# Transposed retention projections, and the retention state's product in three rounded passes

### Which function is being tuned?

```python
def retention_chunk(state, q, k, v, log_g):
    ...
    scores = jnp.einsum('bthd,bshd->bhts', q, k) * decay[None]
    inner = jnp.einsum('bhts,bshe->bthe', scores, v)
    q_decay = jnp.exp((i[:, None] + 1.0) * log_g[None, :])
    cross = jnp.einsum('bthd,bhde->bthe', q * q_decay[None, :, :, None], state)
    k_decay = jnp.exp((t - 1.0 - i)[:, None] * log_g[None, :])
    new_state = jnp.exp(t * log_g)[None, :, None, None] * state + jnp.einsum('bshd,bshe->bhde', k * k_decay[None, :, :, None], v)
    return new_state, inner + cross

def odd_layer_prompt(x, g_mix, w_in, w_out):
    bsz, seq, _ = x.shape
    q, k, v, g = split_ret(rmsnorm(x, g_mix) @ w_in, bsz, seq)
    ...
    state, o = lax.scan(step, state0, (to_chunks(q), to_chunks(k), to_chunks(v)))
    o = o.swapaxes(0, 1).reshape(bsz, seq, R_HEADS, R_VAL_DIM)
    return ret_output(x, o, g, w_out), state.astype(x.dtype)
...
    q = (rmsnorm(x, g) @ w_q).reshape(bsz, t, X_HEADS, X_HEAD_DIM)
    s = jnp.einsum('bthd,bmhd->bhtm', q.astype(F32), mem_k.astype(F32)) * (X_HEAD_DIM ** -0.5)
...
    y_prompt = rmsnorm(xp, norm_final)
    y_sample = rmsnorm(xs, norm_final)
```

### Which lines change?

Projection A now has the weights as the stationary operand and writes queries and keys transposed, unscaled, straight into `qkT`; only the keys are transposed back (two transposes per row tile, not four), and the norm's scale of the rows moves into the scores, the decayed keys and the group norm. The product of queries and state is made of three rounded passes; VectorE splits the state behind each update and the queries behind the second one. In the cross queries the last group begins with the 64 rows' tile, and the last mean of the final norm is taken ahead of the scaling of the tile before. The diff, cut:

```diff
-CROSS = ["S0", "S1", "qs", "pT0", "SS0", "K3", "PV0", "K4", "S2", "SS1", "pT1", "K5", "PV1", "K6", "S3", "pT2", "SS2", "K7",
+CROSS = ["qs", "S0", "S1", "pT0", "SS0", "K3", "PV0", "K4", "S2", "SS1", "pT1", "K5", "PV1", "K6", "S3", "pT2", "SS2", "K7",
          "PV2", "SS3", "pT3"]
...
 
-RB_POINTS = [(2 + 4 * c, f"T{c}") for c in range(NT)] + [(5 + 4 * c, f"ST{c}") for c in range(NT)] + [(18, "T4"), (22, "ST4")]
+RB_POINTS = [(4 + 4 * c, f"T{c}") for c in range(NT)] + [(5 + 4 * c, f"ST{c}") for c in range(NT)] + [(18, "T4"), (22, "ST4")]
 W_STEPS = (3, 8, 10, 12, 26, 28, 30, 36)
...
         weights(s + "q", 1)
-        plan.add(s, acc_uses("acc", ALL))
+        plan.add(s, [(("acc", t), t, t != NT - 1) for t in ALL])
         plan.add(s, [("kT0", 5, True), ("kT1", 6, True)] + [(f"K{p}{m}", 5 + m, True) for p in range(3) for m in range(2)])
...
         kdec_lo = c.take(2, RK)
+        c = Carve(R2r, c.at - 2 * RK - 4 * RK)
+        q_hi, q_lo = c.take(2, P), c.take(2, P)
+        state_hi = R2r[:, 5 * D:5 * D + 2 * RV].rearrange("p (m n) -> p m n", n=RV)
+        state_lo = R1r[:, 0:4 * CW].rearrange("p (m a n) -> p m a n", m=2, n=CW)
 
...
         cross_norm = sem("cross_norm")
+        split_state = sem("split_state")
         v_hi, mix_hi, mix_ready, vx_ready = sem("v_hi"), sem("mix_hi"), sem("mix_ready"), sem("vx_ready")
...
 
-            def gemm_heads(L, stage, between):
+            def gemm_heads(L, stage, between, tag="acc", i=0, ends=ALL):
 
...
                     hi, lo = whi[:, slot], wlo[:, slot]
-                    for n in ALL:
-                        between(PT * g + n)
+                    for place, n in enumerate(ends if g == GPC - 1 else ALL):
+                        between(PT * g + place)
                         if g == 0:
-                            pe.wait_ge(*is_free(stage, ("acc", n)))
+                            pe.wait_ge(*is_free(stage, (tag, n), i))
                         head = slice(n * P, (n + 1) * P)
...
                                 mm = pe.matmul(bank[n][:, :], xs[:, k, :], lo[:, kk, :], start=False, stop=last)
-                        if n == NT:
+                        if place == NT:
                             mm.then_inc(w_used, 1)
...
 
-                gemm_heads(Lin(plan.groups[st + "q"]), st, between=key_step)
+                gemm_heads(Lin(plan.groups[st + "q"]), st, between=key_step, ends=LAST)
                 for name in CROSS:
...
 
-            gemm(Lin(base), "retA", "acc", between=ret_first)
+            gemm_heads(Lin(base), "retA", ret_first)
 
...
                     r = rows(c)
-                    if c == NT:
-                        wait_apart()
+                    if c < NT:
+                        for n in range(2):
+                            mm = tp(bk[:, n * P:(n + 1) * P], qkT[:, 2 + n, c * P:(c + 1) * P])
+                        mm.then_inc(FULL(stage, name), 1)
+                        return
+                    wait_apart()
                     for n in range(4):
...
                     r = rows(c)
-                    pe.wait_ge(*is_drained(stage, f"T{c}", i))
+                    if c == NT:
+                        pe.wait_ge(*is_drained(stage, f"T{c}", i))
                     for k in range(2):
...
                     if c:
-                        pe.wait_ge(*is_drained(stage, f"U{c - 1}1", i))
+                        pe.wait_ge(split_state, 3 * h + c)
                         for k in range(2):
-                            mm = pe.matmul(bk[:, :], qkT[:, k, c * P:(c + 1) * P], rstate[:, k], start=False, stop=(k == 1))
+                            low, out = state_lo[:, k, :, 0:RK], bk[:, :].rearrange("p (a n) -> p a n", n=RK)
+                            pe.matmul(bk[:, :], q_hi[:, k], state_hi[:, k], start=False, stop=False)
+                            pe.matmul(out, q_hi[:, k], low, start=False, stop=False)
+                            mm = pe.matmul(bk[:, :], q_lo[:, k], state_hi[:, k], start=False, stop=(k == 1))
                 elif kind == "U":
...
                 gemm(Lin(base + 2 * GPC, 3 * GPC, h), "ret", "C", h, between=lambda step: retention_steps(RC_POINTS, "ret", h, h, step))
-                gemm(Lin(base + 3 * GPC, 3 * GPC, h), "ret", "A", h, between=lambda step: retention_steps(RA_POINTS, "ret", h, h, step))
+                gemm_heads(Lin(base + 3 * GPC, 3 * GPC, h), "ret", lambda step: retention_steps(RA_POINTS, "ret", h, h, step), "A", h)
             h = RH - 1
...
                     bk = bank_of(stage, (("A" if stage != "retA" else "acc"), t))
-                    copy(QK[:, t], bk[:, :], scale=scale_of(t)).then_inc(FREE(stage, (("A" if stage != "retA" else "acc"), t)), 1)
+                    copy(qkT[:, t, 0:SEQ], bk[:, :]).then_inc(FREE(stage, (("A" if stage != "retA" else "acc"), t)), 1)
 
...
                     bk = bank_of(stage, name)
-                    copy(qkT[:, :, c * P:c * P + r], bk[:, 0:4 * r].rearrange("p (a n) -> p a n", n=r)).then_inc(FREE(stage, name), 1)
+                    if c < NT:
+                        copy(QK[:, c, RK:2 * RK], bk[:, 0:RK]).then_inc(FREE(stage, name), 1)
+                    else:
+                        copy(qkT[:, :, SEQ:SEQ + NS], bk[:, 0:4 * r].rearrange("p (a n) -> p a n", n=r)).then_inc(FREE(stage, name), 1)
 
...
                     act.drain()
-                if j:
+                if 0 < j < NT:
                     finish(j - 1)
...
                 act.activation(stat[0:r, 16 + t:17 + t], stat[0:r, 8 + t:9 + t], ACT.Sqrt).then_inc(std_ready, 1)
+            finish(NT - 1)
             finish(NT)
...
                 do(v.memset(cqz, 0.0))
-                for h in (2, 3):
-                    v.wait_ge(*is_full(st, ("acc", h)))
-                    v.tensor_copy(cqT[:, h, 0:SEQ], bank[h][:, :]).then_inc(FREE(st, ("acc", h)), 1)
+                v.wait_ge(*is_full(st, ("acc", NT)))
+                sample_sum(qs_s[0:NS, :], bank[NT], FREE(st, ("acc", NT)))
+                v.wait_ge(*is_full(st, ("acc", 2)))
+                v.tensor_copy(cqT[:, 2, 0:SEQ], bank[2][:, :]).then_inc(FREE(st, ("acc", 2)), 1)
+                v.wait_ge(w_used, Lin(plan.groups[st + "q"]).at(GPC))
+                v.tensor_copy(cqT[:, 3, 0:SEQ], bank[3][:, :]).then_inc(FREE(st, ("acc", 3)), 1)
                 neg(0)
-                v.wait_ge(w_used, Lin(plan.groups[st + "q"]).at(GPC))
-                sample_sum(qs_s[0:NS, :], bank[NT], FREE(st, ("acc", NT)))
                 for name in CROSS_DVE:
...
             rms_scales(plan.st["n1"], 47, 5)
+            do(v.tensor_tensor(stat[:, 28:32], stat[:, 90:94], stat[:, 90:94], ALU.mult))
             v.wait_ge(x_saved, 80)
...
                     if c < NT:
-                        do(v.tensor_tensor(score, bk[:, 0:P], dec, ALU.mult))
+                        do(v.scalar_tensor_tensor(score, bk[:, 0:P], scale_of(c), dec, ALU.mult, ALU.mult))
                         do(v.tensor_scalar(S_hi[:, c], score, 1.0, None, ALU.mult))
...
 
-            def decayed_keys(h, c):
-                keys, scale = QK[:, c, RK:2 * RK], kd[:, bass.ds(h, 1)]
+            def decayed_keys(stage, i, c):
+                v.wait_ge(*is_drained(stage, f"T{c}", i))
+                keys, scale = QK[:, c, RK:2 * RK], stat[:, 24 + c:25 + c]
                 do(v.tensor_scalar(kdec[:, c % 2], keys, scale, None, ALU.mult))
...
                 own, sam = bass.ds(h, 1), bass.ds(h + RH, 1)
-                do(v.tensor_scalar(stat[:, 51:55], stat[:, 65:73:2], qd2[:, own], EPS, ALU.mult, ALU.add))
+                do(v.tensor_tensor(stat[:, 51:55], stat[:, 65:73:2], stat[:, 28:32], ALU.mult))
+                do(v.tensor_scalar(stat[:, 51:55], stat[:, 51:55], qd2[:, own], EPS, ALU.mult, ALU.add))
                 do(v.tensor_scalar(stat[0:NS, 55:56], stat[0:NS, 73:74], qd2[0:NS, sam], EPS, ALU.mult, ALU.add).then_inc(var_ready, 1))
...
                 newton(stat[:, 80:85], stat[:, 51:56], stat[:, 74:79], stat[:, 56:61])
-                do(v.tensor_scalar(stat[:, 80:84], stat[:, 80:84], qd[:, own], None, ALU.mult))
+                do(v.scalar_tensor_tensor(stat[:, 80:84], stat[:, 80:84], qd[:, own], stat[:, 90:94], ALU.mult, ALU.mult))
                 do(v.tensor_scalar(stat[0:NS, 84:85], stat[0:NS, 84:85], qd[0:NS, sam], None, ALU.mult))
...
                            .then_inc(FREE(stage, name), 1))
+                    if c + 1 < NT:
+                        do(v.tensor_scalar(state_hi[:, m], rstate[:, m], 1.0, None, ALU.mult))
+                        do(v.tensor_tensor(state_lo[:, m, :, 0:RK], rstate[:, m].rearrange("p (a n) -> p a n", n=RK),
+                                           state_hi[:, m].rearrange("p (a n) -> p a n", n=RK).bitcast(F32), ALU.subtract))
+                        if m == 1:
+                            q = qkT[:, 0:2, (c + 1) * P:(c + 2) * P]
+                            do(v.tensor_scalar(q_hi, q, 1.0, None, ALU.mult))
```

(20 more changed lines are left out.)

### Where does the old version spend its time?

How to read it: one execution, slowest core, us unless ns; L and a number is a source line. 1 busy time by engine, 2 the same in 40 slices (tenths; PEclk the granted TensorE clock), 3 DMA queues, 4 the chain that set the end, 5 groups by cost and what they waited for, 6 DMA issues and landing times.

```text
span 3188.5 us, 41745 instructions
## 1 busy us (share of the span) xinstructions
PE 3150.1 (99%) x15027; PEld 2514.9 (79%) x15027; DVE 1060.5 (33%) x1895; ACT 994.2 (31%) x1515; POOL 1070.8 (34%) x454
## 2 busy tenths in 40 slices
PE   8999999999999999999999999999999999999998
PEld 7887777777888787777878777787877778888876
DVE  2202254333113524324142432414243351130235
ACT  6523343333233442222213122221312231123344
POOL 6633333232333133332323333232333333333322
PEclk9999999999999999999999999999999999999999
DMA  7433222223223343334344333433433363332243
GB/s 270 143 88 96 74 68 67 68 70 124 80 80 114 122 162 116 114 114 139 121 129 136 113 114 115 141 121 126 139 120 108 108 232 127 101 124 80 79 130 129
DMA packets 212048, 374.53 MB, mean 117 GB/s; under 512 B 20512, under 2 KB 59520, under 8 KB 208832
## 3 DMA queue, kind: packets, MB, share of 16 engines
q1 hardware_dynamic: 138896, 235.44, 23.8%
q10 hardware_dynamic: 72960, 136.48, 13.0%
HBM read 312.68 MB, written 60.16 MB: 117 GB/s over the span
## 4 chain that ended last, share of the span: by engine, by line
issue 73%; POOL 25%; POOLq 1%; DVE 1%; PE 0%; DVEq 0%; ACT 0%
POOL w_lo L639 25%; POOLq L638 0%; POOLq L636 0%; DVE R L2695 0%; DVE R L2705 0%; POOLq L639 0%; PE bank L1208 0%; PE bank L1207 0%; PE bank L1206 0%; DVE stat L2062 0%; DVE stat L2061 0%; DVEq L2055 0%; DVE stat L2064 0%; DVE stat L2060 0%; DVE stat L2063 0%
## 5 line engine op out<-in xcount | busy, mean ns | idle before, releaser
L639 POOL TENSOR_TENSOR w_lo<-w_raw,w_hi 128x1024 fp32r<-128x1024 f32 x440 | 1058.1, 2406 | 2094.2 <-ACT w_hi L1355 2093.7
L669 PE MATMUL bank<-w_hi,xT_hi 128*128 128x512 f32 (+1 forms) x2688 | 1077.3, 401 | 4.0 <-DVE xT_lo L2084 2.5
L671 PE MATMUL bank<-w_hi,xT_lo 128*128 128x512 f32 (+1 forms) x2688 | 1045.6, 389 | 0.0
L670 PE MATMUL bank<-w_lo,xT_hi 128*128 128x512 f32 (+1 forms) x2688 | 1042.8, 388 | 0.0
L1355 ACT ACTIVATE w_hi<-w_raw 128x1024 fp32r<-128x1024 f32 x440 | 466.0, 1060 | 1358.4 <-PE bank L674 1242.0
L669 PEld LDWEIGHTS bank<-w_hi,xT_hi 128*128 128x128 f32 x2688 | 505.9, 188 | 127.7 <-issue 29.3
L671 PEld LDWEIGHTS bank<-w_hi,xT_lo 128*128 128x128 f32 x2688 | 505.2, 188 | 107.5
L670 PEld LDWEIGHTS bank<-w_lo,xT_hi 128*128 128x128 f32 x2688 | 506.6, 188 | 97.1 <-issue 1.9
L673 PE MATMUL bank<-w_hi,xT_sample 128*128 128x512 f32 (+1 forms) x768 | 302.9, 395 | 0.0
L674 PE MATMUL bank<-w_lo,xT_sample 128*128 128x512 f32 (+1 forms) x768 | 297.6, 388 | 0.0
L1367 ACT ACTIVATE R<-bank 128x512 f32<-128x512 f32 (+5 forms) x230 | 115.1, 505 | 343.0 <-PE bank L711 275.4
(11 more groups left out here) (238 smaller groups left out, 2563.1 us busy)
## 6 DMA issues: line engine op xcount, KB each, us to landing
w_raw<-in_w_in_ret SPq DMA_DIRECT2D x128, 512.0 KB, 3.7
w_raw<-in_w_in_even SPq DMA_DIRECT2D x80, 512.0 KB, 3.6
w_raw<-in_w_in_ret SPq DMA_DIRECT2D x128, 256.0 KB, 3.0
R<-in_state_ret ACTq DMA_DIRECT2D x64, 512.0 KB, 5.4
out_ret_state_sample<-R ACTq DMA_DIRECT2D x64, 512.0 KB, 3.4
w_raw<-in_w_out_ret SPq DMA_DIRECT2D x64, 512.0 KB, 3.6
w_raw<-in_w_out_even SPq DMA_DIRECT2D x32, 512.0 KB, 3.6
mix_scratch<-R ACTq DMA_DIRECT2D x16, 576.0 KB, 3.3
```

The lines of the kernel that those rows point to most:

```text
L639: pool.tensor_tensor(wlo[:, s], raw[:, s], whi[:, s].bitcast(F32), ALU.subtract).then_inc(lo_ready, 1)
L669: pe.matmul(acc, th[:, k, tok], hi[:, kk, 0:width], start=first, stop=False)
L670: pe.matmul(acc, th[:, k, tok], lo[:, kk, 0:width], start=False, stop=False)
L671: mm = pe.matmul(acc, tl[:, k, tok], hi[:, kk, 0:width], start=False, stop=last)
```

### What were the times without the change?

| | |
|---|---|
| median of 3 runs | 3196.5 us |
| the profiled execution's own time | 3190.24 us |
| its span | 3188.5 us |
| granted TensorE clock, mean | 0.998 |
| PE busy | 3150.1 us (99%), 15027 instructions |
| PEld busy | 2514.9 us (79%) |
| DVE busy | 1060.5 us (33%), 1895 instructions |
| ACT busy | 994.2 us (31%) |
| POOL busy | 1070.8 us (34%), 454 instructions |

### Faster or slower?

Run time went up by 0.89%.

The changed kernel took 3222.88 us (median of 4 runs, 3219.6 to 3229.28) against 3196.05 us before (3193.48 to 3198.38): a ratio of 1.0089, 95% interval 1.0075 to 1.0103. It is slower by 27 us. The profiled execution took 3229.28 us, so its span is some 6 us above the median's. Its mean granted clock was 0.995, that of the other three 0.996 to 0.997.

What follows compares the result with a forecast made beforehand. TensorE was taken as the bound: 12 us saved against 16 us of waits gave +4 us, or about 30 us if held, +18 us; weighing both, +9.5 us gave 3206 us, 8 in 10 between 3192 and 3221.

Steps and rivals of the forecast that it cites:

- both waits of the mechanism: TensorE waits at the samples' state updates: 2.0 us a head from queued splits, 3.5 to 4 us if GpSimd holds them.
- the split stands ahead of the sample update's drain, with no slack: First chunk, shared bank: the second update's split puts about 2.2 us before VectorE's drain; TensorE waits 16 us in all.
- GpSimd may hold the first rounding: First split, starting inside GpSimd's 2.4 us subtraction, may be held to its end, delaying the second state update too.
- the held case: Splits held by GpSimd: TensorE waits 3.5 to 4 us a head, about 30 us in all, net +18 us.
- What TensorE saves: Query-state product 7 us, two fewer transposes in each of 32 tiles 5 us; together 12 us.
- Cross queries and tail: The cross queries' new order gives about nothing; the earlier mean takes some 0.3 us off the tail.

Runs made afterwards that it cites:

- the reordered kernel: The changed kernel with the first chunk's query split and chunk 2's decayed keys moved elsewhere in VectorE's queue: 3206.71 us, ratio 1.0036.
- both of the other edits together: The changed kernel with rounding by tensor_tensor, and first query split and chunk 2's decayed keys moved in VectorE's queue: 3211.18 us, ratio 1.0051.

### Why was the prediction wrong?

The change made the kernel 27 us slower (3222.9 against 3196.1 us); 3206 us, with a range of 3192 to 3221, had been predicted. The direction was right and both waits of the mechanism were named; what failed is the weight given to the second of them, and its size.

**The main cause.** Splitting the retention state on VectorE delays the drains of the one PSUM bank in which TensorE forms the updates of the prompt's and of the samples' states. TensorE waits 38.1 us there over eight heads, where it waited not at all before. With all the splitting and all three passes kept, but the first split reading the bank instead of SBUF, and the first query split and one pair of decayed keys moved to idle places in VectorE's queue, those waits fell to 8.5 us and the kernel took 3189.8 us, where the kernel before, measured beside it, took 3192.5 us. With the splits taken out and the fp32 product put back the waits were gone and it took 3187.5 us, against 3194.3 us for the kernel before.

**That the split stands ahead of the sample update's drain, with no slack: right.** The prediction saw that the new work stands ahead of the drain of the first half of the samples' second update, and priced the wait at 2.0 us a head; 2.28 us was measured. It had put the new instructions at 2.2 us, and behind the second update they took that (1454.21 to 1456.45 us). Moving 1.6 us of VectorE's work from between the two drains, with nothing removed, took that wait down to 0.32 us and the kernel to 3206.7 us, 12.4 us above the kernel before that was measured beside it, in place of 26.8 us.

**That GpSimd may hold the first rounding: right, but weighed as an even chance.** This is the step that failed. The prediction worked out both cases, +4 us without the hold and +18 us with it, and took +9.5 us, between them. The hold happened in every head (in seven the rounding took 2.5 to 2.7 us instead of 0.43 us, in the first one the subtraction behind it 2.73 us instead of 0.69 us), and the second state update was drained 2 us late. With the hold taken as certain the forecast would have been 3214.5 us, still 8 us short.

The hold cost 1.72 us a head, in a wait ahead of the samples' second update. With the first split made from the bank, where it is not held, that wait was gone in all eight heads. That the hold was to be expected could be read from the trace before the change. The heads follow each other every 184.6 to 185.7 us, and in seven of the eight the rounding, put 0.1 us behind the first update's copy as it then ran, would have started 0.02 to 0.04 us behind the start of GpSimd's subtraction, in the last one 0.19 us behind. The prediction looked at one head. Nor did it matter much which of the two started first. In the first head they started 0.01 us apart and the rounding was not held, but the subtraction behind it was, and GpSimd's operation took 2.69 us in place of 2.40:

```profile
1259.15 2.69 POOL L644 TENSOR_TENSOR w_lo<-w_raw,w_hi 128x1024 fp32r<-128x1024 f32 x1 [9.06 <-ACT w_hi L1368]
1259.16 0.43 DVE L2633 TENSOR_SCALAR R_rounded<-R 128x512 fp32r<-128x512 f32 x1
1259.66 2.73 DVE L2634 TENSOR_TENSOR R_rounded<-R,R_rounded 128x512 fp32r<-128x512 f32 x1
```

**What the held case cost: too small.** The prediction had 3.5 to 4 us a head, about 30 us in all; 38.1 us were measured, 4.85 us in most heads, and 2.4 us more because the matmul behind each wait starts 0.1 us late. It left out a third wait of 0.85 us at the samples' fifth update, where the rounding of the third chunk's second state half took 2.00 us inside a GpSimd operation in the same way. It also left out TensorE's clock. In the profiled execution, after the two waits, it fell to its lower level for about 3 us in four of the eight heads, matmuls started every 0.43 us in place of 0.23 us, and that came to 6 us. The median execution took 6 us less than the profiled one at a mean clock 0.001 to 0.002 higher, so little of this cost may be in it.

**What TensorE saves: 12 us predicted, 14.9 us measured in the retention.** Two of four transposes are worth 0.22 us of 0.44 us in each of 32 tiles, 7.0 us, predicted as 5. The product in three rounded passes takes 1.39 us where fp32 took 1.72 us, in each of 24 products, 7.9 us, predicted as 7. This error hid part of the other one: had the saving been sized right, the forecast would have been 3 us lower still. The sum closes: 38.1 us of waits, 2.4 us behind them, 6 us of slow clock and 0.7 us more at the scores, less 14.9 us, is 32.3 us, and the stretch from the first scores to the last sample update grew by 31.9 us in the profiled execution. Without the slow clock it is 26 us, beside the 26.8 us between the medians.

**Cross queries and tail: about nothing, as said.** TensorE's wait for the normalized scores grew from 1.1 to 2.1 us in each of the two cross attentions, while a wait of 1.0 us for the samples' queries went; and the last chain of VectorE, from the last residual sum's start to the last scaling's start, shrank by 0.5 us (6.34 to 5.82 us).

**Which of VectorE's operations are held.** The first idea tried, that only a tensor_scalar is held, was wrong: with a tensor_tensor as the rounding the operation took 2.92 us and the kernel 3233.9 us. An operation reading the PSUM bank at the same moment took 0.69 us. The Trainium skill says this on the page "SBUF — State Buffer", section "Who interferes with whom": VectorE and GpSimd share a pair of SBUF ports as an exclusive lock, which a VectorE instruction needs if it has two SBUF inputs (against a GpSimd instruction that reads SBUF) or is in a two-port mode, and whoever is first keeps it for the whole instruction. The traces here agree: 2.66 and 2.92 us for SBUF-only operands under a 2.4 us GpSimd operation, 0.69 us with a PSUM operand. Which mode an instruction ran in is in no trace here.

### What carries over to other kernels?

Work given to an idle engine is free only if it is not queued ahead of something the bottleneck engine waits for: VectorE was busy a third of the time, and 2 us in the wrong place of its queue still cost 2 us a head. List, for the busiest engine, each buffer it reuses and who drains it, and measure the slack from the trace; where it is next to nothing (0.18 us here), new work goes behind that drain, or where the queue is empty. And when a new VectorE rounding or subtraction with SBUF operands alone can meet a long GpSimd operation, price it at the end of that operation, or let it read PSUM while the values are still there. Look in the trace at which operations this holds for: the batch norm statistics of a 128x512 tile, which read SBUF too, took 0.69 us inside the same GpSimd operation in the kernel before (it started at 1441.33 us, GpSimd's operation at 1440.89 us).

### What did the hardware show that was not expected?

- A single wait of 2.1 us was followed by the low clock in all eight heads (near 60 matmuls at the slow rate, with the first split read from the bank), while waits of 1.7 and 2.3 us about 2 us apart led to it in only four heads, and a wait of 2.0 us (both of the other edits together) in two. With 1.72 and 0.32 us (the reordered kernel) it never fell. So 14 us less waiting gave 4 us; what decides whether a wait triggers it stays open here.
- The rounding tensor_scalar of 512 columns takes 0.43 us from SBUF and 0.69 us from PSUM. Under GpSimd's subtraction the slower form was the faster one, 0.69 against 2.66 us.
